# Up-projection of the MLP by one level of Strassen's scheme, squares through DRAM

### What is the reference?

```python
    x = x + merged @ w_out
    h2 = rms_norm(x, norm2)
    x = x + jnp.square(jax.nn.relu(h2 @ w_up)) @ w_down   # 1024 -> 4096 -> 1024
    return rms_norm(x, final_norm)
```

### What was edited?

Two output blocks (`m`) and two halves of the tokens (528 each) and two halves of the input channels (even and odd blocks, 4 each) make a 2 x 2 problem. Seven products of half size replace eight; each is done in two column sets (`c`) of 264 tokens, 4 input blocks x 3 matmuls. Four of the seven token operands are sums (made in place in `x1`, whose content is first stored to DRAM and read back), three are blocks of the activations (`bH`, `bL`). VectorE makes four weight sums per pair and combines the products in `room` and `parts`. ReLU and square are one instruction there. The squares are stored to DRAM, and are read, scaled and split for the down-projection, which now follows the whole up-projection, in four groups as before. GpSimd does splits of weights (and of one token operand) only.

```diff
+        ORDER = ("P1", "P3", "P2", "P5", "P6", "P4", "P7")
+        BANKS = {"P1": (dense[0], dense[1]), "P2": (dense[0], dense[1]), "P3": (work[3], work[4]), "P4": (work[3], work[4]),
+                 "P5": (dense[2], work[0]), "P6": (work[1], work[2]), "P7": (work[1], work[2])}
...
+            def strassen(p, name, c):
...
+                elif name == "P1":
+                    pe.wait_ge(sem(f"d_free{c}"), N_MLP)
+                    if c == 0:
+                        pe.wait_ge(sem("h_lo"), 42 + KD)
...
+                if name == "P2":
+                    wait_again(pe, "part_read", 4 * p + 1 + c)
...
+                for k in range(KH):
+                    for i, (w, x) in enumerate(((wH, xH), (wH, xL), (wL, xH))):
+                        ins = PE.matmul(BANKS[name][c][:, 0:QN], w[:, k], x[:, k, cols], start=(k == 0 and i == 0),
+                                        stop=(k == KH - 1 and i == 2))
+                ins.then_inc(again("u_part"), 1)
```

ScalarE at the start of the up-projection, and in a pair:

```diff
+            up_hi(2)
+            up_hi(3)
+            wait_again(act, "t_sum", 4)
+            t_hi("P5", slice(0, 4))
+            for name in ("P6", "P4", "P7"):
+                t_hi(name, slice(0, 3))
+            scaled(KD - 1)
+            wait_again(act, "t_sum", 5)
+            for name in ("P6", "P4", "P7"):
+                t_hi(name, slice(3, 4))
+            for p in range(NU):
+                pair(p)
...
+                for c in range(2):
+                    part_copy(p, "P1", c, 1, 0)
+                more(4)
+                for c in range(2):
+                    part_copy(p, "P3", c, 0, 1)
+                more(5, 6, 7, 8, 9, 10)
```

VectorE in a pair:

```diff
+                if p + 1 < NU:
+                    w_first(p + 1)
+                for c, x in enumerate(sets):
+                    wait_again(dve, "u_part", u_part(p, "P2", c))
+                    wait_again(dve, "part_read", 4 * p + 1 + c)
+                    used(V.tensor_tensor(x[:, 0, 0], x[:, 1, 0], bank("P2", c), ALU.add), p, 1 + c)
...
+                for c, x in enumerate(sets):
+                    wait_again(dve, "u_part", u_part(p, "P7", c))
+                    used(V.tensor_tensor(x[:, 1, 0], x[:, 1, 1], bank("P7", c), ALU.add), p, 9 + 3 * c)
+                    used(V.tensor_tensor(x[:, 1, 1], x[:, 1, 0], bank("P5", c), ALU.add), p, 10 + 3 * c)
+                    used(V.tensor_tensor(x[:, 1, 0], x[:, 1, 0], bank("P4", c), ALU.subtract), p, 11 + 3 * c)
+                for c, x in enumerate(sets):
+                    x = x.rearrange("p m h t -> p (m h t)")
+                    V.scalar_tensor_tensor(out=x, in0=x, scalar=0.0, in1=x, op0=ALU.max, op1=ALU.mult).then_inc(again("u_squared"), 1)
```

```diff
+            def u_scaled(q, t):
+                wait_again(dve, f"u_in{t}", 16 * q + 16)
+                for half in range(2):
+                    k = slice(KH * half, KH * half + KH)
+                    V.tensor_tensor(u_in[:, t, k], u_in[:, t, k], rms2[:, t:t + 1].to_broadcast([P, KH, TN]), ALU.mult).then_inc(sem("u_made"), 1)
+
+            def u_low(q, t):
+                for half in range(2):
+                    k = slice(KH * half, KH * half + KH)
+                    dve.wait_ge(sem("u_hi"), 6 * q + 2 * t + half + 1)
+                    V.tensor_tensor(uL[:, k, TN * t:TN * t + TN], u_in[:, t, k], uH[:, k, TN * t:TN * t + TN].bitcast(F32), ALU.subtract).then_inc(sem("u_lo"), 1)
+
+            u_scaled(0, 0)
+            u_low(0, 0)
+            for t in range(1, NG):
+                u_scaled(0, t)
+                u_low(0, t)
...
+            for q in range(3):
                 for m in range(8):
...
+                    down_hi(N_MLP + 8 * q + m + 2)
+                    if m == 7:
+                        for t in range(NG):
+                            u_hi(q + 1, t)
```

More of the change, by code:

```diff
@@ new lines, in build @@
+        sc_b.close()
+        sc_i = ExitStack()
+        u_in = sb("u_in", [P, NG, KD, TN], F32, sc_i)
+        sc_i.close()
+        uH, uL = hH, hL
+        tH, tL = (x[:].rearrange("p k t -> p (k t)").rearrange("p (o k t) -> p o k t", o=4, k=KH) for x in (hH, hL))
+        x1_d = dram("x1_scratch", [KD, P, T])
+        u_d = dram("u_scratch", [DFF // P, P, T])
+        s_first = fill[:].rearrange("p a t -> p (a t)")[:, 0:KH * P].rearrange("p (k d) -> p k d", d=P)
+        T_AT = {"P5": 0, "P6": 1, "P4": 2, "P7": 3}
@@ L1672, in build, with u_part, quarters, sets_stored @@
+        def u_part(p, name, c):
+            return 14 * p + 2 * ORDER.index(name) + c + 1
+        def quarters(k):
+            x = room[:, 0:4 * QN] if k % 3 == 0 else parts[:, k % 3 - 1].rearrange("p m h t -> p (m h t)")
+            return x.rearrange("p (m h t) -> p m h t", m=2, h=2)
+        def sets_stored(q, s):
+            return 16 * sum(k % 3 == s for k in range(8 * q + 8))
+        def halves_of(x):
+            return x.rearrange("p (h t) -> p h t", h=2)
         xcol = room[:, 0:NT9 * P].rearrange("p (t d) -> p t d", d=P)
@@ L1764, in end_sync @@
                         load_cols(sp, n0, n0 + 2 * i + 2, w_out, (o + 2) * P)
-            w_up, w_down = (a[n][0].rearrange("(k p) n -> p k n", p=P) for n in ("w_up", "w_down"))
+                    if o == 4:
+                        up_load(0)
+                    if o:
+                        x1_store(o - 1)
+            x1_store(KD - 1)
+            sp.wait_ge(sem("w_split"), N_MLP + 2)
+            up_load(1)
+            wait_again(sp, "t_lo", 5)
+            wait_again(sp, "t_lo_pool", 2)
+            sp.dma_start(x1[:], x1_d.rearrange("k p t -> p k t")).then_inc(again("x1_in"), 16)
+            for p in range(NU):
+                if p + 2 < NU:
+                    wait_again(sp, "uw_lo", 7 * p + 7)
+                    up_load(p + 2)
+                if p == NU - 1:
+                    wait_again(sp, "uw_lo", 7 * NU)
+                    for m in range(2):
+                        down_load(0, m)
+                    wait_again(sp, "u_part", u_part(p, "P2", 1))
+                    for t in range(NG):
+                        u_load(0, t)
+                for c in range(2):
+                    k = 2 * p + c
+                    wait_again(sp, "u_squared", k + 1)
+                    for m in range(2):
+                        sp.dma_start(halves_of(u_d[2 * p + m])[:, :, QN * c:QN * c + QN], quarters(k)[:, m]).then_inc(again(f"u_out{k % 3}"), 8 * 2)
             for q in range(0, 4):
                 for m in range(8):
[L1768 to L1771, removed]
+                    if q or m >= 2:
+                        down_load(q, m)
+                    if 2 <= m < 2 + NG and q < 3:
+                        sp.wait_ge(sem("u_lo"), 6 * q + 2 * m - 2)
+                        u_load(q + 1, m - 2)
             done(sp, N_LAST - 1, 2)
@@ L1807, in end_pool @@
                     n0, o = N_OUT + j, 2 * i + j
-                    split_lo(pool, n0, n0 + 2 + 2 * i)
+                    if o < KD - 2:
+                        split_lo(pool, n0, n0 + 2 + 2 * i)
+                    if o == KD - 1:
+                        for x in range(2):
+                            up_lo(x)
                     pool.wait_ge(sem("x1_squared"), o + 2)
@@ L1811, in end_pool @@
                     pool.wait_ge(sem("sq_added"), o + 2)
[L1813 to L1830, removed]
+            for x in range(2, 7):
+                up_lo(x)
+            for i, k in enumerate((slice(0, 3), slice(3, 4))):
+                wait_again(pool, "t_hi", (4, 7)[i])
+                G.tensor_tensor(tL[:, T_AT["P7"], k], x1_t("P7")[:, k], tH[:, T_AT["P7"], k].bitcast(F32), ALU.subtract).then_inc(again("t_lo_pool"), 1)
+            for x in range(7, 7 * NU):
+                up_lo(x)
+            for n in range(N_MLP, N_LAST + 2):
+                split_lo(pool, n, n)
+            for m in range(6):
+                pool.wait_ge(sem("w_hi"), N_LAST + m + 3)
+                G.tensor_tensor(wdL[:, m], Wraw[:, (N_LAST + m) % 2], wdH[:, m].bitcast(F32), ALU.subtract).then_inc(sem("w_split"), 1)
         def end_scalar(act):
@@ L1889, in end_scalar, with scaled, up_hi @@
             branch(KD // 2 - 1, True)
+            def scaled(o):
+                wait_again(act, "x1_out", 16 * o + 16)
+                act.wait_ge(sem("h_lo"), 43 + o)
+                act.wait_ge(sem("x1_squared"), o + 2)
+                A.activation(x1[:, bass.ds(o, 1)], x1[:, bass.ds(o, 1)], ACT.Copy, scale=vec[:, bass.ds(NORM2 + o, 1)]).then_inc(again("g_set"), 1)
+            def up_hi(x):
+                p, name = x // 7, SPLIT[x % 7]
+                if x < 4:
+                    act.wait_ge(sem("d_done"), 3 * (N_MLP + x // 2))
+                else:
+                    pp, before = (x - 4) // 7, SPLIT[(x - 4) % 7]
+                    wait_again(act, "u_part", u_part(pp, before, 1))
+                if name in ("P1", "P2", "P4"):
+                    wait_again(act, f"uw_in{p % 2}", 32 * (p // 2) + 32)
+                else:
```

(219 more changed lines are left out.)

124 lines of the change are left out of this document (81 added, 43 removed).

### Where does the old version spend its time?

How to read it: one execution, slowest core, us unless ns; L and a number is a source line. 1 busy time by engine, 2 the same in 40 slices (tenths; PEclk the granted TensorE clock), 3 DMA queues, 4 the chain that set the end, 5 groups by cost and what they waited for, 6 DMA issues and landing times.

```text
span 1805.7 us, 32551 instructions
## 1 busy us (share of the span) xinstructions
PE 1761.9 (98%) x13848; PEld 1711.4 (95%) x13848; DVE 730.7 (40%) x1480; ACT 611.4 (34%) x1357; POOL 488.6 (27%) x296
## 2 busy tenths in 40 slices
PE   7999999999999999999999999999999999999997
PEld 6899999999999998898899999999999999999997
DVE  6933814616513133435762265213531253125323
ACT  6623533434334334444343333102320132013313
POOL 1131121311221111111354354323431243224510
PEclk9999999999999999999999999999999999999999
DMA  6333223313325435576443223111211121112212
GB/s 167 98 83 95 67 82 97 105 50 104 87 89 163 157 96 163 178 222 194 146 147 96 68 74 94 58 40 56 89 52 48 53 88 59 47 53 87 83 36 85
DMA packets 243053, 173.98 MB, mean 96 GB/s; under 512 B 20630, under 2 KB 232067, under 8 KB 242524
## 3 DMA queue, kind: packets, MB, share of 16 engines
q1 hardware_dynamic: 207580, 131.28, 24.9%
q10 hardware_dynamic: 35328, 40.62, 6.8%
HBM read 134.14 MB, written 48.15 MB: 101 GB/s over the span
## 4 chain that ended last, share of the span: by engine, by line
PE 91%; DVE 6%; issue 1%; ACT 1%; DMA 1%; POOL 0%; ACTq 0%; DVEq 0%; SPq 0%; POOLq 0%
PE dense L211 44%; PE dense L236 27%; PE dense L2221 5%; PE work L1536 2%; PE work L211 1%; PE work L1585 1%; PE work L1529 1%; PE work L1054 1%; PE work L1546 1%; DVE xs L378 1%; PE work L1159 1%; PE work L1146 0%; PE work L2169 0%; PE work L1156 0%; PE work L1179 0%
## 5 line engine op out<-in xcount | busy, mean ns | idle before, releaser
L200 POOL TENSOR_TENSOR WL<-Wraw,WH 128x1024 fp32r<-128x1024 f32 (+1 forms) x124 | 297.4, 2399 | 958.7 <-ACT WH L195 841.1
L236 PE MATMUL dense<-hH,WH 128*128 128x352 f32 x1104 | 369.7, 335 | 0.5 <-POOL WL L200 0.5
L236 PE MATMUL dense<-hH,WL 128*128 128x352 f32 x1104 | 356.0, 322 | 0.0
L236 PE MATMUL dense<-hL,WH 128*128 128x352 f32 x1104 | 355.1, 322 | 0.0
L211 PE MATMUL dense<-hH,WH 128*128 128x352 f32 x840 | 272.4, 324 | 0.0
L211 PE MATMUL dense<-hL,WH 128*128 128x352 f32 x840 | 269.3, 321 | 0.0
L211 PE MATMUL dense<-hH,WL 128*128 128x352 f32 x840 | 269.2, 321 | 0.0
L211 PE MATMUL dense<-gH,WH 128*128 128x352 f32 x768 | 247.5, 322 | 1.4 <-POOL WL L200 0.8
L211 PE MATMUL dense<-gL,WH 128*128 128x352 f32 x768 | 247.8, 323 | 0.0
L211 PE MATMUL dense<-gH,WL 128*128 128x352 f32 x768 | 247.8, 323 | 0.0
L195 ACT ACTIVATE WH<-Wraw 128x1024 fp32r<-128x1024 f32 (+1 forms) x125 | 129.8, 1038 | 260.9 <-PE dense L211 241.4
(11 more groups left out here) (364 smaller groups left out, 2462.5 us busy)
## 6 DMA issues: line engine op xcount, KB each, us to landing
Wraw<-in_w_in SPq DMA_DIRECT2D x51, 512.0 KB, 4.4
Wraw<-in_w_up SPq DMA_DIRECT2D x32, 512.0 KB, 4.0
Wraw<-in_w_down SPq DMA_DIRECT2D x32, 512.0 KB, 3.6
cache<-in_cache_win SPq DMA_DIRECT2D x20, 512.0 KB, 7.1
qkv_scratch<-fill ACTq DMA_DIRECT2D x54, 176.0 KB, 2.0
raw<-qkv_scratch SPq DMA_DIRECT2D x6, 1584.0 KB, 10.7
out_win_s<-in_cache_win ACTq DMA_DIRECT2D x16, 512.0 KB, 3.9
gb_scratch<-fill ACTq DMA_DIRECT2D x24, 176.0 KB, 3.4
```

Source lines behind the costliest of these rows:

```text
L200: G.tensor_tensor(WL[:, s, 0:k], Wraw[:, s, 0:k], WH[:, s, 0:k].bitcast(F32), ALU.subtract).then_inc(sem("w_split"), 1)
L236: ins = PE.matmul(dense[t][:, 0:TN], w[:, s, k, :], x[:, k, TN * t:TN * t + TN], start=(k == 0 and i == 0), stop=(k == KD - 1 and i == 2))
```

### What were the times without the change?

| | |
|---|---|
| measured time | 1805.36 us |
| span of the profiled execution | 1805.7 us |
| PE busy | 1761.9 us (98%), 13848 matmuls |
| PEld (weight loads) busy | 1711.4 us (95%) |
| DVE busy | 730.7 us (40%) |
| ACT busy | 611.4 us (34%) |
| POOL busy | 488.6 us (27%) |
| chain that ended last | PE 91%, DVE 6%, issue 1%, ACT 1%, DMA 1% |
| DMA | 173.98 MB, mean 96 GB/s |

### What was predicted before the run?

TensorE was taken as the bound: its gain of 37 us would show in full, against 42 us of waits at four edges, with more likelier than less. Predicted: 1813 us, 1792 to 1838 in 8 of 10.

### Did it help?

New time over old: 1.0213, so slower.

The changed kernel takes 1843.52 us (median of 4 runs, 1841.95 to 1847.03) against 1804.96 us of the kernel before in the same comparison: 1.0213 times as long, 95% interval 1.0198 to 1.0227. That is 38.6 us slower, outside the range of the forecast. The profiled execution spans 1844.9 us, 39.2 us more than the one before. It was the longest of the four, 3.5 us above their median, so its span lies about 3 us further above the spans of the later runs than the medians do.

The account below looks back on a forecast made before the run.

Parts of the forecast that it names:

- 264-column matmuls cost their columns plus 12 ns: Up-projection: each of the 2688 new matmuls takes 110 + 12 = 122 ns, 328 us in all against 365 us before.
- The four edges named beforehand: Four places around the up- and down-projections where TensorE would wait because overlap is lost: 6, 8, 15 and 13 us, sum 42.
- The wait for the last low part of the activations: Start of the up-projection: the first product needs the last output block's low part in full, some 6 us.
- The first pair of output blocks: Up-projection start: token splits queue on ScalarE and VectorE before the copy the second product in that bank needs, 8 us.
- The entry to the down-projection: From last product to down-projection: VectorE combines, squares, scales and splits, TensorE waiting 15 us in all.
- The three later boundaries between groups of the down-projection: Token split stands behind a weight split that waits for the last job: 4.3 us each, 13 us.
- The steady state holds: Up-projection pairs: TensorE has 20.5 us per pair, VectorE needs about 15, so overlap still hides its work.
- VectorE beside GpSimd: VectorE rows reach 2.9 ns per column beside GpSimd, so more than the 42 us sum is likelier than less.
- the 37 forecast: Up-projection: TensorE gains 37 us from the smaller products, showing in full because TensorE is the path.

### Why was the prediction wrong?

**The main cause.** The seven products save what arithmetic says, and waits of TensorE, with a half clock behind the longer ones, take back twice that. TensorE's up-projection went from 366 to 327 us, 39 less. Its waits in the MLP went from 2.1 to 61.7 us, 59.6 more. Behind eight of them the matmuls ran for a while at 1.2 instead of 2.4 GHz; counted from start to start of the matmuls in the trace, that cost 17.4 us. Together 38.0 us, and the profiled span grew by 39.2; the other 1.2 us lie ahead of the MLP. With the residual read back late, a fourth result set, and token splits ahead of the weight split, nothing of the scheme being touched, the kernel took 1798.95 us, 0.9964 times the kernel before: those waits and the half clock behind them account for 44.6 us of the changed kernel's time, more than the whole 38.6 us of loss.

**That 264-column matmuls cost their columns plus 12 ns: right.** The forecast was 122 ns, read from 352 columns at 158 (159 over a longer stretch); the trace has 122. The page TensorE: Matmul & The Clock Gate of the Trainium skill, in its section Back-to-back issue gap, gives N / 2.4 + 2.5 ns for the gap of an isolated matmul at the full clock; by it the two sizes would be an estimated 149 and 112 ns. Both traces have some 10 ns more, and the measured spacing decides.

**The four edges named beforehand: right as a sum of waits, in part by luck.** The wait for the last low part of the activations was put at 6 us and was 4.7. The first pair of output blocks was put at 8: the copy behind ScalarE's and VectorE's token splits, as named, held TensorE 4.7 us, and another 2.9 us were the low part of a weight block behind GpSimd's token splits, which was not named. The entry to the down-projection was put at 15 and was 13.2. The three later boundaries between groups of the down-projection were put at 13 and were 5.2 + 5.2 + 6.7 = 17.1. Together 42 forecast, 42.6 measured. For the boundaries the cause was the one named: with ScalarE's token splits moved ahead of the weight split alone, the kernel took 1821.76 us, 21.8 less. The other three were not tested by an edit, and 25.5 us of wait stand there.

**"The steady state holds": wrong, and the first failed step.** It was argued from busy times: VectorE about 15 us of the 20.5 us of a pair (its terms as written add up to 12.0, and 12.1 were measured). Load was not the limit. Each pair of output blocks gives two result sets, and in a ring of three buffers the pair's second copy waits for a store that starts only when the pair before has been squared. The chain there is VectorE's last combinations and the square, the issue, the transfer (2.7 to 4.9 us) and the copy, and it ends after TensorE wants the bank. The sum contained no transfer at all. It cost 10.1 us of waits, and they vanished with a fourth buffer, nothing else changed (1827.19 us, 16.3 less).

**Not seen: the read-back.** The read of 4.2 MB of residual back from DRAM stood at the head of the queue that the pairs' weights and stores use, and held TensorE for 8.3 us in the second pair. Moved to a late pair, with nothing else changed, it gave 1835.16 us, 8.4 less.

**Not seen: the price of waiting is more than the wait.** The sum took a wait at its length. In this trace the granted clock fell to 0.50 in each wait of 4.3 us and more in the MLP and came back only 3 to 6 us after TensorE had restarted. With useless matmuls in the waits of the three later boundaries the boundary was no shorter, but the clock stayed at 1.00 and each of the two whole groups behind it took 91.65 us instead of 94.0 and 93.9. The page TensorE: Matmul & The Clock Gate of the Trainium skill, section Terms, puts the penalty at the throttled time times one minus the share of clock pulses passed, here one half. At the first of these boundaries the clock was at half for some 7 us, which would be an estimated 3.5 us; 2.4 were lost, and in the first 2.4 us of the stretch TensorE was still idle, so for the rest the trace agrees.

**Why the centre was off by 31 us.** The forecast's own terms come to 1810 us and were raised to 1813 for VectorE beside GpSimd. That worry was real: a scaling of 1408 columns took 1.61 us alone and up to 3.82 beside a weight split, and at each later boundary the first low part took 2.61 us instead of 1.61. But where TensorE waited for it this is some 5 us in all, and it lies inside the 42.6 us. The page SBUF — State Buffer of the Trainium skill, section Terms, says of the port pair shared by the two engines that it is held for a full instruction and the loser is blocked. The trace agrees: of the difference of 2.2 us, the split's run beside the scaling (2.3 us) accounts for all. The missing 31 us are the two waits on transfers (18.4 us), the half clock (17.4 us) and the 1.2 us ahead of the MLP, less the 2 us that the products saved beyond the 37 forecast, 1 us of small waits, and the 3 us that had been added for the contention. The range had room for more of the named kind of wait, not for two kinds that were not in the sum.

**Where the half clock cost its 17.4 us, and what stays open.** Behind the waits of the first two pairs it cost 2.2, 2.5 and 2.4 us, in the first down group 1.9 and 1.5, and at the three later entries 2.1, 2.0 and 2.8 (2.4, 2.3 and 2.8 by the length of what follows). The 1.9 us were no loss in time: with useless matmuls in that wait they were gone, and TensorE then waited so much longer for VectorE. In the up-projection the half clock was not removed by itself. What sets how long a wait may be stays open: through one of 2.9 us the clock stayed at 1.00 in the changed kernel, and in three of the other runs it was at 0.50 for a while behind waits of 2.9 us (twice) and 2.4 us (twice), which cost 1.4 to 1.6 us each.

### What carries over to other kernels?

Before a tuned stream of matmuls is cut up, count for every new buffer from which end to which start its store must fit, beside the engines' loads: a ring of three for two results per step made most steps wait for the step before. Put bulk transfers that are needed late behind the small ones needed now on the same queue, and put work for data that is free ahead of work that waits for the last job. Price a wait of TensorE of 4 to 9 us at its length plus 2 to 3 us, as measured here.

### What did the runs show of the hardware that was not expected?

- The granted clock fell to 0.50 in all eight waits of TensorE of 4.3 us or more in the MLP, and a wait of 5.2 us cost 7.6 us in all. Through the wait of 2.9 us (1081 to 1084 us) it was 1.00, but behind a wait of the same length at the same place it was 0.50 (1082 to 1085 us) in the run with the residual read back late, and behind one of 2.4 us (1126.5 to 1129.5 us) in the run with useless matmuls. The same length of wait went either way.
- Two 0.5 MB loads issued behind a 4.2 MB one kept SyncE's issuing busy for 12 us, and the loads took 18.4 us to land against 5.5 us as the median of that load. The later stores stood behind them.
- TensorE's useless matmuls in plain float32, 352 columns, took 0.59 us each (5.32 us for 9), against 0.159 us for one in fp32r.
